# The third tap of a short convolution, computed on VectorE instead of TensorE

### Which function is being tuned?

```python
def short_conv(u, prefix, conv_w):
    # depthwise causal width-3 conv: out[t] = sum_j w[j] * u[t - (CONV_WIDTH-1) + j]
    ext = jnp.concatenate([prefix.astype(u.dtype), u], axis=1)
    L = u.shape[1]
    y = conv_w[0] * ext[:, 0:L]
    for j in range(1, CONV_WIDTH):
        y = y + conv_w[j] * ext[:, j:j + L]
    return y, ext[:, -(CONV_WIDTH - 1):]

def trunk_layer(...):
    ...
    b_g, c_g, xc, q, k, v, gates = jnp.split(proj, SPLITS, axis=-1)
    conv_out, conv_tail = short_conv(c_g * xc, conv_prefix, conv_w)
    y_conv = jnp.einsum('blc,cd->bld', b_g * conv_out, w_br_conv)
    attn_out, k_tail, v_tail = attn_fn(...)
    ...
```

### What does the change do?

The matrix multiplication now makes taps 0 and 1 alone, and `diag` holds and rebuilds 16 matrices instead of 24. VectorE computes tap 2 and adds the two others from PSUM in one `scalar_tensor_tensor` into an f32 buffer of two halves (`tmpc`, already there), waits for that result, and multiplies the buffer by b_g. In tile 5 a second such instruction handles the sample columns. The bank is handed back after the addition rather than after the product. In the spreading of attention a convolution counts 2 instead of 3.

```diff
 def with_attention(work, events):
-    cost = [{"conv": 3, "mod": 10, "carry": 0}.get(s[0], 8) for s in work]
+    cost = [{"conv": 2, "mod": 10, "carry": 0}.get(s[0], 8) for s in work]
...
-    diag = sb("diag", [128, 24, 128], BF16)
+    diag = sb("diag", [128, 16, 128], BF16)
...
-            for j in range(3):
-                ins = mm(bank(b)[:, lo:Tp], diag[:, j * 8 + m, :], u_p[g.side][:, m, lo + j:j + Tp], j == 0, j == 2)
+            for j in range(2):
+                ins = mm(bank(b)[:, lo:Tp], diag[:, j * 8 + m, :], u_p[g.side][:, m, lo + j:j + Tp], j == 0, j == 1)
...
-            emptied[b] = (v_evac, ("conv", t, l, m))
+            emptied[b] = (v_evac, ("taps", t, l, m))
...
         def convolved(t, l, m):
-            s, lo = TL[t].side, TL[t].lo(l)
+
+            g, lo = TL[t], TL[t].lo(l)
+            s, Tp = g.side, g.Tp
+            pv, tv = bank(bank_of["conv", t, l, m]), tmpc[:, m % 2, :]
+            w2 = vecsT[:, row(48, l) + m:row(49, l) + m]
             dve.wait_ge(ps_full, "conv", t, l, m)
+            if conv_user[m % 2]:
+                dve.wait_ge(v_evac, "conv", *conv_user[m % 2])
+            conv_user[m % 2] = (t, l, m)
+            ins = e.scalar_tensor_tensor(out=tv[:, lo:Tp], in0=u_p[s][:, m, lo + 2:Tp + 2], scalar=w2, in1=pv[:, lo:Tp], op0=ALU.mult, op1=ALU.add)
+            if g.has_s:
+                v_evac.done(ins)
+                ins = e.scalar_tensor_tensor(out=seqs(tv[:, Tp:T]), in0=u_s[:, m, :, 2:10], scalar=w2, in1=seqs(pv[:, Tp:T]), op0=ALU.mult, op1=ALU.add)
+            v_evac.done(ins, ("taps", t, l, m))
+            dve.wait_ge(v_evac, "taps", t, l, m)
             dve.wait_ge(a_evac, "bg", t, l, m)
-            v_evac.done(tt(big[s][:, 16 + m, lo:T], bank(bank_of["conv", t, l, m])[:, lo:T], big[s][:, 16 + m, lo:T], ALU.mult), ("conv", t, l, m))
+            v_evac.done(tt(big[s][:, 16 + m, lo:T], tv[:, lo:T], big[s][:, 16 + m, lo:T], ALU.mult), ("conv", t, l, m))
...
         def diagonals(group, l):
...
-            for j in range(3):
+            for j in range(2):
                 for c in range(NCH):
```

More of the change, by code:

```diff
@@ L747, in conv @@
             pe.wait_ge(v_set, "diag", g.group, l)
-            for j in range(3):
-                ins = mm(bank(b)[:, lo:Tp], diag[:, j * 8 + m, :], u_p[g.side][:, m, lo + j:j + Tp], j == 0, j == 2)
+            for j in range(2):
+                ins = mm(bank(b)[:, lo:Tp], diag[:, j * 8 + m, :], u_p[g.side][:, m, lo + j:j + Tp], j == 0, j == 1)
             if g.has_s:
-                for j in range(3):
-                    ins = mm(bank(b)[:, Tp:T].rearrange("p (s i) -> p s i", i=8), diag[:, j * 8 + m, :], u_s[:, m, :, j:j + 8], j == 0, j == 2)
+                for j in range(2):
+                    ins = mm(bank(b)[:, Tp:T].rearrange("p (s i) -> p s i", i=8), diag[:, j * 8 + m, :], u_s[:, m, :, j:j + 8], j == 0, j == 1)
             ps_full.done(ins, ("conv", t, l, m))
             bank_of["conv", t, l, m] = b
-            emptied[b] = (v_evac, ("conv", t, l, m))
+            emptied[b] = (v_evac, ("taps", t, l, m))
         def scores(t, l, n, kb):
@@ L1016, in vector_program @@
         tmpn_user, pt_user, held = {}, {}, {"ff1": None}
+        conv_user = {0: None, 1: None}
         def tt(out, a, b, op):
```

### Where does the old version spend its time?

How to read it: one execution, slowest core, us unless ns; L and a number is a source line. 1 busy time by engine, 2 the same in 40 slices (tenths; PEclk the granted TensorE clock), 3 DMA queues, 4 the chain that set the end, 5 groups by cost and what they waited for, 6 DMA issues and landing times.

```text
span 2458.8 us, 44749 instructions; the slowest of 8 cores (2451.3 to 2458.8 us)
## 1 busy us (share of the span) xinstructions
PE 2394.6 (97%) x16704; PEld 1444.3 (59%) x16704; DVE 1019.1 (41%) x1975; ACT 1001.0 (41%) x1811; POOL 246.8 (10%) x470
## 2 busy tenths in 40 slices
PE   6899999999999999999999999999999999999997
PEld 4555666665667655556665556665555666555564
DVE  1256441335551435561145644043647215465512
ACT  2444442344452445353244454244535324444421
POOL 1110111111011010011010000100000101001000
PEclk9899999999999999999999999999999999999999
DMA  9765789987668855367556465775545755635561
GB/s 187 128 109 96 119 141 148 157 144 131 115 113 138 203 99 91 66 128 118 100 91 109 71 125 104 120 174 114 100 70 87 119 100 95 106 68 89 94 105 58
DMA packets 75647, 278.42 MB, mean 113 GB/s; under 512 B 8688, under 2 KB 9840, under 8 KB 75376
## 3 DMA queue, kind: packets, MB, share of 16 engines
q0 software_dynamic: 67104, 244.35, 60.2%
q1 hardware_dynamic: 8336, 31.21, 3.8%
HBM read 509.60 MB, written 14.17 MB: 213 GB/s over the span
## 4 chain that ended last, share of the span: by engine, by line
PE 87%; DVE 4%; DMA 4%; issue 2%; ACT 2%; POOL 0%; DVEq 0%; ACTq 0%; SPq 0%; POOLq 0%
PE pall L568 87%; DMA wslot<-w_in 2%; DVE att L1019 1%; DVE big L1019 1%; DVE hu L1019 1%; DMA wslot<-w_ff 1%; DMA xT<-xin 1%; DVE hu L1053 1%; ACT att L951 0%; ACT L893 0%; ACT L935 0%; POOL wslot L1312 0%; ACT att L956 0%; DVE xT L1019 0%; ACT rstd L893 0%
## 5 line engine op out<-in xcount | busy, mean ns | idle before, releaser
L568 PE MATMUL pall<-hu,wslot 128*128 128x384 bf16 (+2 forms) x7776 | 1284.5, 323 | 16.0 <-DVE hu L1053 7.9
L568 PEld LDWEIGHTS pall<-hu,wslot 128*128 128x128 bf16 x7776 | 753.2, 98 | 501.6 <-issue 51.2
L568 PE MATMUL pall<-big,wslot 128*128 128x384 bf16 (+3 forms) x5512 | 901.0, 318 | 5.7 <-DVE big L1019 4.7
L568 PEld LDWEIGHTS pall<-big,wslot 128*128 128x128 bf16 x5512 | 526.4, 98 | 333.7 <-issue 15.5
L1019 DVE TENSOR_TENSOR big<-big 128x384 bf16<-128x384 bf16 (+2 forms) x481 | 166.2, 353 | 328.7 <-ACT big L937 313.7
L937 ACT ACTIVATE big<-pall 128x384 bf16<-128x384 f32 (+1 forms) x384 | 178.2, 481 | 244.6 <-PE pall L568 242.4
L1019 DVE TENSOR_TENSOR att<-att,Etab 128x1024 bf16<-128x1024 f32 (+1 forms) x144 | 171.4, 1193 | 182.0 <-ACT att L951 181.5
L1019 DVE TENSOR_TENSOR big<-pall,big 128x384 bf16<-128x384 f32 (+1 forms) x288 | 151.4, 542 | 146.2 <-PE pall L568 120.2
L904 ACT ACTIVATE sqr<-pall 128x384 bf16<-128x384 f32 (+1 forms) x96 | 46.3, 482 | 379.3 <-PE pall L568 379.3
L1019 DVE TENSOR_TENSOR hu<-hu,rstd 128x768 f32<-128x768 f32 (+1 forms) x96 | 89.3, 930 | 237.2 <-ACT rstd L895 237.2
L1312 POOL DMA_DIRECT2D wslot<-w_ff x192 | 101.4, 529 | 838.8 <-PE pall L568 838.5
(11 more groups left out here) (90 smaller groups left out, 1075.5 us busy)
## 6 DMA issues: line engine op xcount, KB each, us to landing
wslot<-w_ff POOLq DMA_DIRECT2D x192, 512.0 KB, 10.5
wslot<-w_in POOLq DMA_DIRECT2D x150, 512.0 KB, 9.5
wslot<-w_ada POOLq DMA_DIRECT2D x48, 512.0 KB, 12.4
wslot<-w_brc POOLq DMA_DIRECT2D x24, 512.0 KB, 7.4
wslot<-w_bra POOLq DMA_DIRECT2D x24, 512.0 KB, 6.5
wslot<-w_o POOLq DMA_DIRECT2D x24, 512.0 KB, 6.9
xT<-xin SPq DMA_DIRECT2D x12, 768.0 KB, 12.3
yout<-xT SPq DMA_DIRECT2D x24, 384.0 KB, 10.0
```

The costliest lines, as they stand in the source:

```text
L568: return pe.e.matmul(out, lhsT=lhsT, rhs=rhs, start=start, stop=stop, **kw)
```

### How long did it take before?

| | before |
|---|---|
| median of 3 runs | 2465.1 us |
| fastest run | 2462.94 us |
| profiled execution, its own time | 2460.34 us |
| span of its slowest core (profile) | 2458.8 us |
| TensorE busy | 2394.6 us, 97% |
| VectorE busy | 1019.1 us, 41% |
| ScalarE busy | 1001.0 us, 41% |
| TensorE's share of the chain that ended last | 87% |
| mean granted clock of TensorE, 8 cores | 0.991 to 0.995 |

### What was predicted before the run?

TensorE was taken to bound the kernel almost everywhere, with VectorE close beside it in the convolution stage. Six stages 2.5 us longer gave +15 us in place of -15, lowered to +8: 2473 us, range 2449 to 2496.

### Did it help?

The kernel now needs 1.6% more time.

The changed kernel is slower: 2502.1 us (median of 6 runs). Its ratio to the kernel before is 1.0158, with a 95% interval of 1.0145 to 1.0171, so about 39 us were lost. The ratio leaves out runs in which one die was disturbed; without those the kernel before ran in 2463 to 2465 us beside it. The profiled execution took 2502.66 us.

A forecast was written before the change was run, and what follows sets the result against it.

The forecast's parts named there:

- 2.5 us longer per stage: Convolution stage: 4 us more on VectorE, of which the bank ring hides about 1.5 us; over six stages +15 us.
- VectorE's surplus in a stage: Convolution stage with five attention units: the added instructions, about 0.55 us per convolution, put 4 us more on VectorE than before.
- The ring of banks: Convolution stage: the ring of PSUM banks was to hide about 1.5 us of VectorE's 4 us of extra work.
- Partly offset where attention is sparser: Stages with sparser attention were to lose less, so the +15 us over six stages was taken as +8 us.
- TensorE's saving, 15 us: 96 convolutions, one tap of 0.163 us less each: about 15 us off TensorE, all on the chain that ends last.
- The strongest way to the other side: Ring and respread attention hide VectorE's additions in the convolution stages, TensorE keeps its whole saving: 2450 us.

### Why was the prediction wrong?

The main cause of the outcome, 1.0158 times the time before, about 39 us more: VectorE executes in order, and in the convolution stage its line, with the 2.46 us wait for ScalarE's exponential in each unit of attention, sets the end. The third tap was put into that line behind the wait. In one stage VectorE got 7.95 us of busy time and 2.8 us of waiting for its own result; 4.7 us of slack took that up in part, and the stage grew from 57.9 to 63.8 us. With nothing changed but VectorE's order, so that one convolution runs inside each wait for the exponential, the ratio fell to 1.0009 at the same amount of work. (The same order in the kernel before gave 0.9964, so some 0.45% is the price of the tap even there.)

- **The mechanism was right, its size was not: the step that failed is "2.5 us longer per stage".** I had forecast that VectorE's instructions queue behind a wait that moves with them, and that the slack is small (0.45 us in a unit with two convolutions). From that I made 4 us more on VectorE in a stage, let the ring of PSUM banks hide 1.5 of them, took six times 2.5 as 15 us, and lowered this to 8 for sparser attention. The stage grew by 5.9 us and the six together by 33.6 on one core. The kernel lost 39 us, on the forecast side but outside the range (2502.1 against at most 2496), and within 2% of the time before, as I had held most likely. The next three points are the parts of that error.
- **VectorE's surplus in a stage, 4 us: it was 5.9.** I priced a convolution at 0.55 us, the length of the product from PSUM. The addition takes 0.607 us, but the larger part that I left out is the wait for its own result: start to start, the product follows after 0.78 us, and after 0.53 us where another product stands between. The busy time and the own waits together are (7.95 + 2.8) / 16 = 0.67 us for each convolution. For a unit with four convolutions I had set 2.2 us against 1 to 1.7 us of slack, so 0.5 to 1.2 us longer; one grew by 2.06 us (9.00 to 11.06), with 0.94 us of slack used up. Making the product one convolution later, so that VectorE does not wait for its own result, gave back 0.94%, 23 us (not the price of that wait alone, as the bank is handed back earlier too).
- **The ring of banks hides 1.5 us: it hid nothing.** In the stage TensorE's wait for VectorE went from 0.6 to 7.0 us; TensorE stood waiting for the bank that the addition had still to free. The stage grew by VectorE's own surplus, 5.9 us, not by 2.5.
- **"Partly offset where attention is sparser", 7 us off: there was no such offset.** No stage got shorter. Those of the first group grew less, by 3.4 and 1.7 us on core 7 (the 1.7 flatters: the kernel before had a half-clock stretch in that stage on this core, and four cores that had none in either kernel grew by 3.3 to 3.4). But those of the last group grew by 8.0 and 8.5 us, for two things that the sum left out. Each convolution of tile 5 carries a second addition for the sample columns; and in the changed kernel each of these stages holds a half-clock stretch on every core (last section). With the product made one convolution later, where these stages hold no such stretch, they grew by 3.8 us and those of the second group by 2.8, so the second addition is worth about 1 us a stage. The six stages on core 7 grew by 33.6 of that core's 38.8 us; the other 5.2 us lie in the first group outside its stages, vary there from kernel to kernel, and are not explained by these runs.
- **TensorE's saving, 15 us, "lies on the chain that ends last": false, though the sum did not count on it.** The forecast took 15 us longer "in place of" 15 us saved. With the tap left out, and no work on VectorE in its place, the kernel gained 7 us (ratio 0.9973): TensorE's waits for VectorE's products rose from 8.7 to 18.2 us (that run kept the new spread of the attention, whose share in it stays open). With TensorE's third tap put back beside VectorE's, the ratio was 1.0149 against 1.0158: in the changed kernel the saving is worth nothing that shows.
- **The strongest way to the other side, 2450 us, was out of reach.** Even with the tap left out altogether the kernel took 2459.9 us.
- **The change of the attention's spread** was not priced in the forecast, and rightly: with the old spread the changed kernel stands at 1.0160.

Two places of the Trainium skill bear on this. "PSUM — Partial Sum Buffer", section "Engine vs sequencer instructions", says that VectorE's queue is strictly first in, first out. The trace agrees: the additions stand behind the 2.46 us wait though their inputs lie ready (matmuls that ended at 970.87 us were added from 975.79 on), and moving one convolution ahead of the instruction that waits is what brought 1.49% back. "VectorE: DVE Perf Modes", section "The DRAIN you can't avoid", says of a chain of copies that a semaphore after each costs nothing extra. It does not say that those copies wait for one another. For an instruction that waits for the one just before it the claim doesn't hold here: it starts 0.25 us later (0.78 against 0.53 us after the start of that one). The measurement decides.

What was not tried: both moves together, the convolution inside the wait and the product one later. Whether the tap would then pay against the kernel before with the same order (ratio 0.9964) stays open.

### What carries over to other kernels?

Before work is moved from a busy engine to one that looks idle, split the receiver's idle time in that very stage: a wait that follows from its own earlier instruction (here 15 us of the 21 us idle) is no room unless the new work is put inside it in program order. Price a chain of two dependent instructions start to start, with the wait for the own result, not by their lengths. And where two engines run close together in a stage, shortening one is worth only the distance to the other: with the tap left out and not made up for, 16 matmuls less in a stage saved 0.9 us of 2.6.

### What did the runs show of the hardware that was not expected?

In the changed kernel TensorE's granted clock fell to half (its 1.2 GHz level) for short stretches: between 300 and 2440 us two on core 7 and six on core 0, the slowest, where the kernel before had none or one on each core. In the convolution stages of the second and third group the eight cores have 22 of them together, and the kernel before has none. One of them on core 7, with what lies around it (columns: stretch, its length, then busy time and count of TensorE, its weight loads, VectorE, ScalarE and GpSimd, then granted clock, DMA share, GB/s):

```profile
1794.60:1804.60 10.00, 8.07 (x53) 4.18 (x52) 7.02 (x13) 3.86 (x6) 0.89 (x2) 1.00 0.40 62
1804.60:1808.00 3.40, 3.40 (x12) 1.59 (x11) 3.23 (x7) 0.00 (x0) 0.00 (x0) 0.50 0.66 130
1808.00:1818.00 10.00, 9.03 (x90) 5.11 (x89) 6.12 (x13) 4.18 (x6) 0.53 (x1) 1.00 0.29 48
```

In the 10 us ahead TensorE was busy for 8.07, the rest waiting, 1.69 us of it for VectorE's addition just before the fall. At half clock it made 12 matmuls in 3.40 us. Eight products take 1.30 us at the full level (947.72 to 949.02 in the kernel before), 12 would be 1.95, so such a stretch holds TensorE up by some 1.5 us, an estimate from these rows.

What that costs the kernel depends on where it falls. The convolution stage of the second group's first layer, with such a stretch in it on core 2, is as long as on core 7 without one (63.80 us). TensorE's busy time is 1.35 us longer there (56.92 against 55.57) and its idle time as much shorter: the stretch lies in time that it would have spent waiting:

```profile
957.44:1021.22 63.78, 56.92 (x343) 28.77 (x341) 44.94 (x71) 24.64 (x38) 3.71 (x7) 0.97 0.33 57
```

That of the first group's first layer, on core 4 without and on core 6 with one, is 1.7 us longer with it (before, it took 59.98 us on both):

```profile
186.58:249.97 63.39, 55.08 (x341) 28.69 (x340) 44.88 (x71) 24.24 (x37) 3.76 (x8) 1.00 0.58 87
184.19:249.27 65.08, 56.76 (x340) 29.26 (x340) 44.90 (x71) 24.23 (x37) 3.77 (x8) 0.97 0.52 86
```

So their number doesn't give a share of the loss. The 22 stretches were still 18 with TensorE's third tap put back and 18 with the old spread; with a convolution put into the wait for the exponential, and with the product made one convolution later, there were none. That fits the waits for VectorE as what brings them about, but no run was made to show it.
